# One inference step of a two-layer hybrid decoder: the last attention round written out and joined to the output projection, and four cache copies moved to an earlier stage

### Which function is being tuned?

```python
def short_conv_layer(x, prev, g, w_in, w_conv, w_out):
    T = x.shape[1]
    u = rms_norm(x, g) @ w_in
    b_gate, c_gate, h, z = jnp.split(u, 4, axis=-1)
    c = c_gate * h
    cp = jnp.concatenate([prev.astype(c.dtype), c], axis=1)
    conv = w_conv[0] * cp[:, 0:T]
    for j in range(1, CONV_W):
        conv = conv + w_conv[j] * cp[:, j:j + T]
    y = jax.nn.silu(z) * (b_gate * conv)
    return x + y @ w_out, cp[:, T:]
...
def nsa_query(x, pos, g, w_qz, g_q):
    B, T, _ = x.shape
    HD = N_HEADS * HEAD_DIM
    u = rms_norm(x, g) @ w_qz
    q = rope(rms_norm(u[..., :HD].reshape(B, T, N_KV, GRP, HEAD_DIM), g_q), pos)
    z = jax.nn.silu(u[..., HD:4 * HD]).reshape(B, T, N_BRANCH, N_HEADS, HEAD_DIM)
    gate = jax.nn.sigmoid(u[..., 4 * HD:]).reshape(B, T, N_BRANCH, N_HEADS, 1)
    return q, z * gate

def nsa_out(x, o3, zg, w_out):
    B, T = x.shape[:2]
    o = (o3.reshape(B, T, N_BRANCH, N_HEADS, HEAD_DIM) * zg).sum(axis=2)
    return x + o.reshape(B, T, N_HEADS * HEAD_DIM) @ w_out
```

### What was edited?

- The 8th attention round is written out behind a loop of seven, on TensorE, VectorE and ScalarE. In it TensorE keeps gate parts 22 and 23 back, does the compressed and window outputs of the prompt and the 16 transposes first, and then the two gate parts.
- In that round VectorE computes the selected output of the request (`selected_out`) before the second gate unit, gates 14 heads of the compressed branch early (`gate_ahead`), copies the window output of the prompt to SBUF, and makes four low parts of the prompt's gated sum within the round.
- ScalarE makes the high parts of the prompt's gated sum, and the first four splits of the output weights, within the round. The first wait for an output unit's result (`y_full`) comes two granules later.
- The output units change places in PSUM: unit 0 uses the pair of banks at 2, unit 1 the pair at 0, and unit 1 starts behind the wait for `ze_out`.
- Four of the eight window copies are issued among the weight loads of the projection out of the mixing layer; three remain in the key and value projection and one in the query projection. These loops of SyncE over two steps are written out.
- The store of the prompt's part of an output unit no longer waits for the copy of the decode part.

```diff
@@ -346,6 +347,7 @@
         def gated_sample(q):
             return (slice(None), piece(q), slice(NP, NT)), oTs[:, piece(q)]
 
+        out_bank = lambda u: 2 - 2 * (u % 2)
         OUT_ORDER = [(u, q) for q in range(4) for u in range(2)] + [(u, q) for u in range(2, 8) for q in range(4)]
         x_first = [a[:].rearrange("p b c -> p (b c)")[:, 0:2 * NT].rearrange("p (k t) -> p k t", t=NT) for a in (kcT, vcN)]
 
@@ -394,27 +396,30 @@
                     wload(sp, w_in_a[0], n % 2, i * UNIT + (1, 2, 3, 0)[n // 2] * D, i * 8 + n, n)
                     if n % 2 == 0:
                         page_loads(i - 1, n // 2)
+            def window_copy(b):
+
+                sp.dma_start(win_s[bass.ds(b, 1), 0:WIN - T].rearrange("o l c g d -> o (l c g d)"),
+                             state_win[bass.ds(b, 1), T:WIN].rearrange("o l c g d -> o (l c g d)")).then_inc(wcopy, 16)
+
             for i in range(2):
                 for n in range(8):
                     wload(sp, w_out_a[0], n % 2, i * (4 * UNIT) + n // 2 * UNIT, i * 8 + U_MIX + n, n)
                     if i == 0 and n % 2 == 0:
                         page_loads(B - 1, n // 2)
-
-            def window_copy(b):
-
-                sp.dma_start(win_s[bass.ds(b, 1), 0:WIN - T].rearrange("o l c g d -> o (l c g d)"),
-                             state_win[bass.ds(b, 1), T:WIN].rearrange("o l c g d -> o (l c g d)")).then_inc(wcopy, 16)
+                    if n % 4 == 3:
+                        window_copy(i * 2 + n // 4)
 
             sp.dma_start(wgt, w_qz[0, :, 4 * HDALL:4 * HDALL + GATES].rearrange("(k p) c -> p k c", p=P)).then_inc(wg_in, 16)
             with sp.Fori(0, 3) as i:
                 for n in range(8):
                     wload(sp, w_kv, n % 2, i * (8 * HD) + n // 2 * UNIT, i * 8 + U_KV + n, n)
-                    if n % 4 == 3:
-                        window_copy(i * 2 + n // 4)
-            with sp.Fori(0, 2) as i:
+                    if n == 7:
+                        window_copy(i + 4)
+            for i in range(2):
                 for n in range(8):
                     wload(sp, w_qz[0], n % 2, i * (4 * UNIT) + n // 2 * UNIT, i * 8 + U_QUERY + n, n)
-                window_copy(i + 6)
+                if i == 1:
+                    window_copy(7)
 
             def zload(i, use):
                 u, kk, s = use // 8, use % 8, use % ZS
...
@@ -1141,25 +1146,38 @@
                 m_bank(9)
                 t_emptied("prompt", 2, 0)
                 prompt_out(0).then_inc(m_full, 1)
-                z_part(22)
-                z_part(23)
-                m_bank(10)
-                t_emptied("prompt_cmp", 0, 0)
-                for t in range(2):
-                    last = mm(ps[:, 7, t * NP:(t + 1) * NP], pvst[0:PBK, :], pcTp[0:PBK, t, :])
-                last.then_inc(m_full, 1)
+                if not last_round:
+                    z_part(22)
+                    z_part(23)
+
+                def cmp_out():
+                    m_bank(10)
+                    t_emptied("prompt_cmp", 0, 0)
+                    for t in range(2):
+                        last = mm(ps[:, 7, t * NP:(t + 1) * NP], pvst[0:PBK, :], pcTp[0:PBK, t, :])
+                    last.then_inc(m_full, 1)
+
+                if not last_round:
+                    cmp_out()
                 pe.wait_ge(s_free, i * NSU + NSU)
                 prompt_out(1).then_inc(s_full, 1)
                 assert t_at[0] == NTU
-
-
-            pe.wait_ge(m_free, B * NMU + 1)
-            pe.wait_ge(s_free, B * NSU + 1)
-            pe.wait_ge(ze_out, B * 3 + 1)
-            for br in (1, 2):
-                for b in range(B):
-                    last = tr(ps[:, 4 + 2 * (br - 1) + b // 4, b % 4 * P:(b % 4 + 1) * P], oS[:, br, b, :])
-            last.then_inc(os_full, 1)
+                if last_round:
+                    cmp_out()
+                    for br in (1, 2):
+                        if br == 2:
+                            pe.wait_ge(s_free, B * NSU + 1)
+                            pe.wait_ge(m_free, B * NMU + 1)
+                        for b in range(B):
+                            last = tr(ps[:, 4 + 2 * (br - 1) + b // 4, b % 4 * P:(b % 4 + 1) * P], oS[:, br, b, :])
+                    last.then_inc(os_full, 1)
+                    z_part(22)
+                    z_part(23)
+
+            with pe.Fori(0, B - 1) as i:
+                attention_round(i, False)
+            attention_round(B - 1, True)
+
             def turn(u):
 
                 pe.wait_ge(x2_out, u + 1)
@@ -1180,13 +1198,15 @@
                     for t in range(2):
                         for k in range(GK):
                             kt = (q * GPS + g) * GK + k
-                            last = products(ps[:, 2 * (u % 2) + t, 0:NT], granule(n * GPS + g, k, slice(t * P, (t + 1) * P)),
+                            last = products(ps[:, out_bank(u) + t, 0:NT], granule(n * GPS + g, k, slice(t * P, (t + 1) * P)),
                                             (hn_hi[:, kt, :], hn_lo[:, kt, :]), kt == 0, kt == KT - 1)
                     last.then_inc(w_used, 1)
 
             for n, (u, q) in enumerate(OUT_ORDER):
                 if u >= 2 and q == 0:
                     pe.wait_ge(x2_out, u - 1)
+                if u == 1 and q == 0:
+                    pe.wait_ge(ze_out, B * 3 + 1)
                 quarter(n)
                 if u == 2 and q == 0:
                     pe.wait_ge(ots_out, 3)
@@ -1466,7 +1486,48 @@
                 dve.wait_ge(zg_out, i * 3 + 3 + 1)
                 link(v.tensor_tensor(o, o, zgP[:, 2], ALU.add))
 
-            def main_step(i, later):
+            AHEAD = 14
+            window_out = S[:, 0:512].rearrange("p (t q) -> p t q", t=2)
+
+            def gate_ahead():
+
+                for hb in range(2):
+                    bs = slice(4 * hb, 4 * hb + 4)
+                    z = zS[:, 0, 0:AHEAD].rearrange("p h (b s) -> p b h s", s=T)[:, bs]
+                    v.tensor_tensor(z, oS[:, 0, bs, 0:AHEAD * T].rearrange("p b (h s) -> p b h s", s=T), z, ALU.mult)
+
...
+                link(ins)
+                if br:
+                    so_far = zS[:, 0, heads] if br == 1 and heads.stop <= AHEAD else oTs[:, heads]
+                    return v.tensor_tensor(oTs[:, heads], so_far, oadd[:, heads], ALU.add)
...
+            def main_step(i, later, last_round=False):
...
@@ -1575,6 +1636,8 @@
                     v.tensor_tensor(a, a, st(32 + 4 * qt, 4).unsqueeze(2).to_broadcast([P, 4, (qt + 1) * P]), ALU.mult).then_inc(pp_ready, 1)
 
 
+                if last_round:
+                    gate_ahead()
                 dve.wait_ge(m_full, i * NMU + 7 + 1)
                 four = lambda a: a.unsqueeze(2).to_broadcast([P, 4, PBK])
                 mask = lambda a: a[:].unsqueeze(2).to_broadcast([P, 2, 2, PBK])
@@ -1596,10 +1659,19 @@
                 link(v.reciprocal(st(48, 4), st(44, 4)))
                 link(v.tensor_tensor(pcs, pcs, four(st(48, 4)), ALU.mult))
-                z_unit(1)
-                dve.wait_ge(sexp_out, i * 5 + 5)
-                link(v.tensor_reduce(st(7), st(SSUM, 5), AX.X, ALU.add))
-                output(8, 1, st(7))
+                def selected_out():
+                    dve.wait_ge(sexp_out, i * 5 + 5)
+                    link(v.tensor_reduce(st(7), st(SSUM, 5), AX.X, ALU.add))
+                    output(8, 1, st(7))
+
+                if last_round:
+                    rest_prompt(0)
+                    selected_out()
+                    z_unit(1)
+                    rest_prompt(1)
+                else:
+                    z_unit(1)
+                    selected_out()
 
                 o = qP[:, bass.ds(i * 2, 2), :]
                 two = lambda bank: ps[:, bank, :].rearrange("p (t q) -> p t q", t=2)
@@ -1607,64 +1679,38 @@
                 dve.wait_ge(m_full, i * NMU + 9 + 1)
                 v.tensor_tensor(o, zgP[:, 1], two(7), ALU.mult).then_inc(m_free, 1)
                 dve.wait_ge(m_free, i * NMU + 9 + 1)
+                if last_round:
+                    rest_prompt(2)
+                    dve.wait_ge(s_full, B * NSU + 1)
+                    v.tensor_copy(window_out, two(6)).then_inc(s_free, 1)
                 dve.wait_ge(m_full, i * NMU + 10 + 1)
                 v.tensor_tensor(zgP[:, 0], zgP[:, 0], two(7), ALU.mult).then_inc(m_free, 1)
                 dve.wait_ge(m_free, i * NMU + 10 + 1)
+                if last_round:
+                    rest_prompt(3)
 
             main_step(0, False)
             PER_MAIN = 28
-            with dve.Fori(1, B) as i:
+            with dve.Fori(1, B - 1) as i:
                 link.enter(i - 1, PER_MAIN)
                 main_step(i, True)
...
+            link.leave(B - 2)
+            main_step(B - 1, True, True)
 
             groups = slice(0, 4), slice(4, 14), slice(14, 16)
-            gate(0, groups[0])
-            rest_prompt(0)
             dve.wait_ge(os_full, 1)
             gates(1, groups[0])
             rest_sample(0)
-            rest_prompt(1)
```

(157 more changed lines are left out.)

### What did one profiled run look like?

One profiled execution on the slowest core, in us unless ns is written; L12 is line 12 of the kernel. 1 busy time (PEld: TensorE's weight loads), 2 busy tenths in 40 slices (PEclk: granted clock), 3 DMA queues, 4 the chain that ended last, 5 costly groups with the idle time before them and its releaser, 6 DMA issues.

```text
span 1760.2 us, 41435 instructions
## 1 busy us (share of the span) xinstructions
PE 1717.9 (98%) x14518; PEld 1615.0 (92%) x14518; DVE 854.4 (49%) x1123; ACT 661.0 (38%) x1273; POOL 1134.5 (64%) x992
## 2 busy tenths in 40 slices
PE   8999999999999998999999999999999999998898
PEld 7999999999999988999999888988898888887898
DVE  5631431441342116234676557565756666576500
ACT  6432333333333344444544332333333333333333
POOL 5766666666667665667667567666665766665565
PEclk9999999999999999999999999999999999999899
DMA  7688888877887555666585486777768787775453
GB/s 226 194 265 271 257 253 264 267 242 260 268 263 248 179 155 198 222 203 208 150 268 167 154 266 205 248 215 221 240 202 256 215 248 225 231 235 169 145 166 102
DMA packets 275442, 386.11 MB, mean 219 GB/s; under 512 B 18775, under 2 KB 210668, under 8 KB 274796
## 3 DMA queue, kind: packets, MB, share of 16 engines
q1 hardware_dynamic: 268842, 372.97, 67.6%
q10 hardware_dynamic: 6500, 11.95, 2.0%
HBM read 375.46 MB, written 25.90 MB: 228 GB/s over the span
## 4 chain that ended last, share of the span: by engine, by line
PE 87%; DVE 6%; issue 4%; POOL 2%; ACT 1%; DMA 0%; POOLq 0%; DVEq 0%; ACTq 0%; SPq 0%
PE ps L680 81%; PE ps L684 6%; POOL w_lo L614 1%; DVE big L1447 1%; DVE big L1218 1%; DVE hn_lo L1212 1%; DVE big L1445 1%; ACT wring L1926 0%; DMA big<-in_w_qz 0%; DVE big L1237 0%; DVE wring L1575 0%; DVE big L1479 0%; POOL w_hi L620 0%; DVE big L1242 0%; POOL big L607 0%
## 5 line engine op out<-in xcount | busy, mean ns | idle before, releaser
L614 POOL TENSOR_TENSOR w_lo<-wring,w_hi 128x512 fp32r<-128x512 f32 x672 | 894.0, 1334 | 395.3 <-ACT w_hi L1698 328.1
L680 PE MATMUL ps<-hn_hi,w_hi 128*128 128x320 f32 (+1 forms) x2960 | 946.5, 320 | 19.1 <-DVE hn_lo L1650 7.7
L680 PE MATMUL ps<-hn_hi,w_lo 128*128 128x320 f32 (+1 forms) x2960 | 919.5, 311 | 0.0
L680 PE MATMUL ps<-hn_lo,w_hi 128*128 128x320 f32 (+1 forms) x2960 | 919.1, 310 | 0.0
L680 PEld LDWEIGHTS ps<-hn_hi,w_hi 128*128 128x128 f32 (+1 forms) x2960 | 559.0, 189 | 46.2 <-issue 27.6
L680 PEld LDWEIGHTS ps<-hn_lo,w_hi 128*128 128x128 f32 (+1 forms) x2960 | 559.6, 189 | 1.8
L680 PEld LDWEIGHTS ps<-hn_hi,w_lo 128*128 128x128 f32 (+1 forms) x2960 | 558.4, 189 | 0.6
L1698 ACT CAST w_hi<-wring 128x512 fp32r<-128x512 f32 x480 | 296.3, 620 | 538.2 <-PE ps L680 525.6
L620 POOL TENSOR_SCALAR w_hi<-wring 128x512 fp32r<-128x512 f32 x128 | 91.3, 714 | 132.7 <-PE ps L680 69.5
L320 ACT COPY big<-ps 128x512 f32<-128x512 f32 x160 | 86.8, 589 | 170.5 <-PE ps L684 169.2
L680 PE MATMUL ps<-big 128*32 128x512 f32 (+7 forms) x1216 | 136.0, 372 | 3.0 <-DVE big L1490 1.6
(11 more groups left out here) (165 smaller groups left out, 1196.1 us busy)
## 6 DMA issues: line engine op xcount, KB each, us to landing
wring<-in_w_in_a SPq DMA_DIRECT2D x128, 512.0 KB, 4.4
big<-in_cache_kv SPq DMA_DIRECT2D x128, 512.0 KB, 5.8
wring<-in_cache_kv SPq DMA_DIRECT2D x192, 256.0 KB, 3.9
wring<-in_w_qz SPq DMA_DIRECT2D x128, 256.0 KB, 3.9
wring<-in_w_kv SPq DMA_DIRECT2D x48, 512.0 KB, 3.6
wring<-in_w_out_a SPq DMA_DIRECT2D x32, 512.0 KB, 3.7
wring<-in_w_qz SPq DMA_DIRECT2D x32, 512.0 KB, 4.5
wring<-in_state_win SPq DMA_DIRECT2D x64, 256.0 KB, 3.8
```

The lines of the kernel that those rows point to most:

```text
L614: nc.gpsimd.tensor_tensor(w_lo[:, h], raw, as_f32(w_hi[:, h]), ALU.subtract).then_inc(split_out, 1)
L680: return nc.tensor.matmul(out, lhsT, rhs, start=start, stop=stop, **kw)
```

### How fast was the old version?

| what | value |
|---|---|
| time, median of 3 runs (lowest to highest) | 1757.3 us (1752.16 to 1757.91) |
| the profiled execution, its own time | 1762.05 us |
| its span | 1760.2 us |
| PE busy (share of the span) | 1717.9 us (98%) |
| PEld busy | 1615.0 us (92%) |
| DVE busy | 854.4 us (49%) |
| ACT busy | 661.0 us (38%) |
| POOL busy | 1134.5 us (64%) |
| chain that ended last | PE 87%; DVE 6%; issue 4%; POOL 2%; ACT 1% |
| HBM | 228 GB/s over the span |
| granted clock of PE, mean | 0.993 |

### Faster or slower?

The kernel now needs 0.5% less time.

| | kernel before | changed kernel |
|---|---|---|
| median time of 17 runs each | 1753.65 us | 1747.12 us |
| lowest to highest | 1751.75 to 1761.13 us | 1743.06 to 1750.18 us |
| ratio to the kernel before | | 0.995, 95% interval 0.994 to 0.9961 |
| span of the profiled execution | 1760.2 us | 1748.4 us |

The changed kernel is faster by 0.5%: 0.005 x 1753.65 is 8.8 us, and the interval gives 6.8 to 10.5 us. The medians alone differ by 6.5 us.

The account below looks back on a forecast made before the run. The prediction took TensorE, busy for 98% of the span, to bound the kernel. Its terms 5 + 3 + 3 + 0.3, about 11 us, led from 1757.3 to 1746 us, with a range of 1739 to 1754 us.

Parts of the forecast that it names:

- That only idle time and clock could be won: Whole kernel: TensorE is busy for 98% of the span and no matmul is removed, leaving only idle time and clock.
- Idle time at the join: Where the last round meets the output projection: moved gate parts, earlier selected output and early gating save about 5 us.
- An idle rest of 1.2 us: Behind the 16 transposes: about 1.2 us idle remains, too short for the clock to fall, giving 3 us of clock.
- Nothing at the last piece of the gated sum: TensorE's 2.5 us wait between 1650 and 1654 us: chain and demand both start earlier, so no gain is counted.
- The wait for the weight's low part: In the output projection: two granules split earlier by ScalarE remove a 2.2 us wait and about 1 us of clock.
- The last store: At the kernel's end: the last store may start 0.3 us earlier.
- The window copies: Moved between stages where TensorE hardly waits: zero gain.
- The rival that ends slower: Last round and mixing projection: instruction loading, order waits and delayed weight loads idle TensorE, clock falls; 1764 us, chance 0.03 slower.

### Why was the prediction right, and which of its sizes were off?

The measured outcome is 1747.12 against 1753.65 us, 0.5% faster. The main cause is that TensorE, which bounds the kernel, idles less where the last attention round meets the output projection. It reaches the projection's first matmul 4.62 us earlier, counted from the last copy of the prompt's scores (27.05 instead of 31.67 us), and the restart at the last piece of the gated sum 6.1 us earlier. From there to the last transposes it takes 97.05 instead of 100.97 us, since a wait of 2.2 us for a weight's low part, and a stretch at a granted clock of 0.79 behind it, are gone. That is 10.0 us in the traces, and 8.8 us (6.8 to 10.5) in the timed runs by their ratio. Undone one at a time, the later gate parts, the two earlier weight splits and the earlier selected output cost 4.4, 3.9 and 2.8 us by the timed runs, each uncertain by some 3 us; together that is more than the whole gain, so these sizes are rough.

The forecast time of 1746 us lies nearer to the measured 1747.12 us than the forecast gain to the measured one: 11 us were taken off 1757.3 us, a median of three runs, where 17 runs gave 1753.65 us. That nearness is luck.

**That only idle time and clock could be won.** Right. Both traces hold 14518 matmuls and transposes, and TensorE is busy for 98% of the span in both.

**Idle time at the join, forecast 5 us.** Near in size, 4.62 us from start to start and 4.2 us of it idle time, but by two errors that offset each other. The gap behind the transposes, which was to shrink from 4.9 to 1.2 us, shrank only to 2.35 us; the waits of 0.7 and 0.9 us ahead of it went altogether. Putting the two gate parts back ahead of the transposes delays the transposes by 3.50 us, the first matmul of the projection by 1.65 us and the last transposes by 2.74 us. Putting the selected output back behind the gate unit makes TensorE wait 1.41 us and delays the first matmul by 1.61 us, where the prediction gave that order and the early gating 0.5 to 1 us together. The remaining 1.4 us were not run apart; the early gating of the compressed branch and the changed order of the PSUM banks may share in them.

**An idle rest of 1.2 us, too short for the clock to fall, and so 3 us of clock.** This step failed. The rest is 2.35 us, and in the trace the granted clock fell to 0.57 over 4 us behind it. The prediction counted only VectorE's work behind the transposes and left out ScalarE's order: the high part of the first decode piece stands behind the split of a weight granule whose buffer gate part 23 is still reading, so the very parts moved to fill the gap hold back what ends it. With these high parts put first, the wait was 1.15 us and the clock stayed at 1.00, as the prediction had it for the kernel as written; from the prompt's scores to the last transposes the trace of that kernel took 3.48 us less, its timed runs 1.1 us less, which is within their noise. The prediction also left out that VectorE's low part of 128x128 takes 1.26 us beside GpSimd's subtractions and 0.28 us alone, about 1 us of the wait. Clock was still won in part, as the fall became shorter: from the first matmul to the last piece 1.46 us, not 3.

**Nothing at the last piece of the gated sum.** Right. The wait there is 2.57 us, before it was 2.77 us, and the clock still falls behind it. VectorE's last gate unit is part of what it waits for: with its reciprocal cut from 4.15 to 0.55 us (over 64 of 640 elements) the wait was 1.48 us. The demand of TensorE and the chain behind the wait moved together. One reason stands in the traces: the chain runs through ScalarE, whose splits wait for TensorE. With the high parts put first, VectorE waited 1.6 instead of 4.2 us for ScalarE, and the restart came 2.60 us earlier.

**The wait for the weight's low part, forecast 2.2 us and about 1 us of clock.** The wait went as forecast, and the clock was sized low: the stretch from the last piece to the last transposes is 3.92 us shorter, so 1.7 us beyond the wait itself. With ScalarE held to two granules fewer again a wait of 1.92 us came back at the same place, and that stretch took 2.17 us more in its trace, with no fall of the clock behind it in that execution: the wait's return is shown, the loss of clock behind it is not. The timed runs put that kernel at a ratio of 0.9972 (0.9958 to 0.9985) to the kernel before, against 0.995 (0.994 to 0.9961) for the changed one.

**The last store, forecast 0.3 us.** This step failed too, at little cost: from the last transposes to the end it is 4.92 us before and 5.10 us after. The prompt's store was issued 0.25 us earlier, but the decode part's store behind it ends the span, and that one did not move.

**The window copies, forecast zero.** Right as far as the traces show. With all eight back in their old places the way from the prompt's scores to the last transposes differs by 0.10 us, and TensorE is busy for all 120 us from 520 to 640 us, in the projection out of the mixing layer, in either case. The timed ratio of 0.9959 (0.9942 to 0.9975) beside 0.995 is compatible with that, but would not rule out a microsecond or two by itself.

**The rival that ends slower, with instruction loading and new waits in the written-out round.** It did not come about: from 1560 us to the end TensorE waits three times in all, each for a result that the kernel before also waited for.

In the traces the parts are 4.6 + 1.5 + 3.9 + 0 = 10.0 us instead of 5 + 3 + 3 + 0.3: the clock at the join was overrated, and what goes with the weight's wait underrated. Clock alone was forecast at 4 us. The mean granted clock of the timed runs, 0.9949 against 0.9938 and 0.9942, gives an estimate of 1.2 to 1.9 us.

### What carries over to other kernels?

Work that is moved into a gap may hold the very buffer that the work ending the gap waits for: follow every engine's own order, not only that of the one that does most, before the gap is counted as filled. Here one such place in ScalarE's order left TensorE 1.2 us more of idle time. Where a kernel is bound by one engine and the gain sought is a few tenths of a per cent, lay the traces over each other at an event just ahead of the change, as spans of single executions differ by more than that for other reasons. Then set the mean granted clock of the timed runs beside the traces: it tells whether a fall that one trace shows, or lacks, is the rule.

### What did the hardware show?

The granted clock did not follow the length of the wait alone. Behind a wait of 2.35 us in the changed kernel it was 0.57 over 4 us; behind waits of 2.36 us and 2.29 us at the same place, in the kernels with two splits less and with the selected output back, it stayed at 1.00. With the window copies back in their old places it fell again behind a wait of 2.35 us. A fall costs about 1.5 us from the first matmul to the last piece (27.22 us in both traces with it, 25.71 and 25.73 us in the two without), which is as much as some parts of the change are worth, and one trace of a variant can hide such a part entirely, as it did with the selected output. The Trainium skill, "TensorE: Matmul & The Clock Gate", section "What's actually happening", says that the chip's watch over TensorE's activity runs free of the kernel, so that the moment of a change of clock varies between runs. These traces agree in so far as nearly equal waits at one place ended both ways; the moment itself was not varied by any run.

VectorE's subtractions and products of two SBUF operands grow when GpSimd's subtractions run beside them: 1.67 us instead of 0.69 us for 128x512, and 1.38 us instead of 0.29 us for 128x128. The Trainium skill, "SBUF — State Buffer", section "Who interferes with whom", says that a VectorE instruction with two SBUF inputs contends with a GpSimd instruction that reads SBUF, and that the port they share is an exclusive lock, so that the one issued later waits. The trace of the kernel with the shorter reciprocal agrees: GpSimd's subtraction ended at 1634.53 us, and VectorE's product, begun at 1633.41 us and 0.69 us long elsewhere, ended at 1635.08 us, as if it had stood until about then. Over the three instructions behind the shorter reciprocal this took back 2.4 us (4.13 against 1.76 us) of the 3.6 us that it saved. The same happens in the changed kernel just before the output projection, where a low part of 128x128 takes 1.26 us instead of 0.28 us while TensorE waits for it.
